# Depthwise convolution in even and odd tokens on TensorE, with taps and selection rounds dealt anew, in a fused transformer block

### What does this kernel compute?

```python
DSA_TOPK_MAX = 256
def causal_depthwise_conv(x, w, b):
    width = w.shape[0]
    y = lax.conv_general_dilated(x, w[:, None, :], (1,), [(width - 1, 0)],
        dimension_numbers=('NWC', 'WIO', 'NWC'), feature_group_count=x.shape[-1])
    return y + b
def dsa_attention(q, k, v, qi, ki, wi, rel_bias):
    n_sel = min(DSA_TOPK_MAX, seq // 4)
    ...
        _, sel = lax.top_k(isc, n_sel)
    ...
def odd_mixer(h, w_in, dw_w, dw_b, ln_g, ln_b, q_norm, k_norm, w_out, rel_bias):
    glu, q, k, v, qi, ki, wi = _split(h @ w_in, ODD_SPLITS)
    ca, cg = jnp.split(glu, 2, axis=-1)
    c = ca * jax.nn.sigmoid(cg)
    c = causal_depthwise_conv(c, dw_w, dw_b)      # 31 taps, 512 channels
    c = jax.nn.silu(layer_norm(c, ln_g, ln_b))
    q = head_rms(q, q_norm); k = head_rms(k, k_norm)
    yd = dsa_attention(q, k, v, qi, ki, wi, rel_bias)
    return jnp.concatenate([c, yd], axis=-1) @ w_out
```

### What does the change do?

The operands of a convolution on TensorE are laid out by the parity of the token: for a group of 64 channels, the even tokens stand on one half of the partitions and the odd ones on the other (268 columns each). A 128x128 block then has up to two entries per column and computes even and odd outputs of 64 channels at once, with 256 columns where there were 512. A unit's eight blocks are four steps of two tokens for two channel groups; n units hold 8n - 1 taps. ScalarE writes the high part in two instructions of 64 partitions, VectorE the low part in two; one parity of each group is then moved to the other partitions by four DMAs of ScalarE's queue. Operands of tiles 2 and 3 are made at the fourth slot of the round before. The units of one convolution accumulate in one PSUM bank and VectorE adds the result once, in four instructions of 64x256, where it added each unit in one of 128x512. TensorE has 15, 23, 15, 15 taps in place of 16, 24, 16, 16; VectorE has 56 in place of 52.

```diff
@@ -33,20 +34,21 @@
 BUCKETS = 32
 TAPS = 4
 DW_TAPS = 31
-TE_TAPS = (16, 24, 16, 16)
+CONV_UNITS = (2, 3, 2, 2)
+TE_TAPS = [KT * n - 1 for n in CONV_UNITS]
 VE_TAPS = [DW_TAPS - n for n in TE_TAPS]
 LRU_C = 8.0
 GLU_FIRST = 2
 ROWS_AFTER = {m: (0, 2, 0, 2) for m in range(2, 8)}
 FIRST_ROW = {m: sum(sum(ROWS_AFTER[k]) for k in range(2, m)) for m in ROWS_AFTER}
-IDX_TAPS = (3, 3, 3, 3, 3)
-ROW_TAPS = {4: 2}
+IDX_TAPS = (3, 3, 3, 3, 4)
+ROW_TAPS = {4: 2, 5: 2, 6: 2, 7: 2}
 ROW_ROUNDS = {4: 3, 5: 4, 6: 4, 7: 5}
-CONV_ROUNDS = (5, 5)
-PAIR_ROUNDS = ((4, 3, 3, 3, 3, 1), (2, 2, 1, 0, 0))
-PAIR_TAPS = ((1, 1, 0, 0, 0, 0), (2, 2, 2, 4, 4), (4, 4, 4, 4, 3))
-TAP_ORDER = [*[(0, TE_TAPS[0] + k) for k in range(VE_TAPS[0])], (1, TE_TAPS[1]), (1, TE_TAPS[1] + 1), (2, TE_TAPS[2]), (3, TE_TAPS[3]),
-             *[(1, TE_TAPS[1] + k) for k in range(2, VE_TAPS[1])], *[(j, TE_TAPS[j] + k) for j in (2, 3) for k in range(1, VE_TAPS[j])]]
+CONV_ROUNDS = (3, 4)
+PAIR_ROUNDS = ((4, 3, 3, 3, 3, 1), (3, 3, 2, 0, 0))
+PAIR_TAPS = ((1, 1, 0, 0, 0, 0), (2, 1, 1, 3, 3), (4, 4, 4, 4, 4))
+TAP_ORDER = [*[(j, TE_TAPS[j] + k) for j in (0, 1) for k in range(VE_TAPS[j])], (2, TE_TAPS[2]), (3, TE_TAPS[3]),
+             *[(j, TE_TAPS[j] + k) for j in (2, 3) for k in range(1, VE_TAPS[j])]]
 SKEW = 640
 COPIES = 8
 
...
+JOINED = {ODD_START + first + c for first, n in zip([IDX_IN + GLU_IN] + [b + 3 for b in ODD_BASE[:3]], CONV_UNITS) for c in range(1, n)}
+LAST_OF = []
+BANK = []
+for _n in range(NUNITS):
+    if _n in JOINED:
+        LAST_OF[-1] = _n
+    else:
+        LAST_OF.append(_n)
+    BANK.append((len(LAST_OF) - 1) % 2)
+
+
+def bank(n):
+    return BANK[n]
+
+
+def units_ahead(n):
+
+    g = next(g for g, last in enumerate(LAST_OF) if last >= n)
+    return LAST_OF[g - 2] + 1
...
+        def phases_of(x):
+
+            return x.rearrange("p (n o) -> p o n", o=2)
+
+        def phase_rows(buf, j, g):
+
+            at = j % 2 * 2 * T + g * PHASE
+            return buf[g * HALF:(g + 1) * HALF, at:at + 2 * PHASE].rearrange("p (o n) -> p o n", n=PHASE)
+
+        def taken_rows(j, g):
+
+            return c_pad[j][g * HALF:(g + 1) * HALF, 0:2 * PHASE]
...
-                if not is_first:
-                    pe.wait_ge(unit_read, n - 1)
-
-            def blocks(s, ks, rhs_hi, rhs_lo, nk=KT, wait=None):
+                if not is_first and n not in JOINED:
+                    pe.wait_ge(unit_read, units_ahead(n))
...
+            def conv_blocks(j, c, n, ks):
+
+                s, ps, lo = n % 2, ps_unit[:, bank(n), :], lo_of_unit[0]
+                for k in ks:
+                    w, g = slice(k * P, (k + 1) * P), k % 2
+                    y, x = slice(g * TH, (g + 1) * TH), j % 2 * 2 * T + 2 * g * PHASE + KT // 2 * c + k // 2
+                    pe.matmul(ps[:, y], w_hi[:, s, w], a_hi[:, x:x + TH], start=(c, k) == (0, 0), stop=False, skip_group_check=True)
+                    pe.matmul(ps[:, y], w_hi[:, s, w], a_lo[:, x:x + TH], start=False, stop=False, skip_group_check=True)
+                    mm = pe.matmul(ps[:, y], lo[:, w], a_hi[:, x:x + TH], start=False, stop=c == CONV_UNITS[j] - 1 and k >= KT - 2,
+                                   skip_group_check=True)
+                return mm
+
             def conv_unit(j, c, n, norms_of=None):
 
                 start_unit(n)
                 if c == 0:
-                    pe.wait_ge(c_lo_done, j + 1)
-                at = j % 2 * 2 * T + KT * c
-                x, x_lo = lambda k: a_hi[:, at + k:at + k + T], lambda k: a_lo[:, at + k:at + k + T]
-                blocks(n % 2, range(KT // 2), x, x_lo)
+                    pe.wait_ge(c_lo_done, 2 * (j + 1))
+                    pe.wait_ge(c_moved, 64 * (j + 1))
+                conv_blocks(j, c, n, range(KT // 2))
                 if norms_of is not None:
                     head_ssq(norms_of)
-                blocks(n % 2, range(KT // 2, KT), x, x_lo).then_inc(unit_done, 1)
+                conv_blocks(j, c, n, range(KT // 2, KT)).then_inc(unit_done, 1)
...
+                    if u == 2:
+                        conv_moves(0)
...
+                conv_moves(1)
...
-                        if u == 1 and it in (1, 2):
-                            conv_high(it + 1)
+                        if u == 4 and it < 2:
+                            conv_high(it + 2)
                         if it:
                             attend(4 + it - 1, u, it == 1)
+                        if u == 0 and it in (1, 2):
+                            conv_moves(it + 1)
...
+                for g in range(2):
+                    act.activation(phase_rows(a_hi, j, g), phases_of(taken_rows(j, g)), ACT.Copy).then_inc(c_hi_done, 1)
+
+            def conv_moves(j):
+
                 at = j % 2 * 2 * T
-                act.activation(a_hi[:, at:at + T + DW_TAPS - 1], c_pad[j], ACT.Copy).then_inc(c_hi_done, 1)
+                act.wait_ge(c_hi_done, 2 * (j + 1))
+                act.wait_ge(c_lo_done, 2 * (j + 1))
+                if j:
+                    act.wait_ge(c_moved, 64 * j)
+                for buf in (a_hi, a_lo):
+                    for g in range(2):
+                        to, taken = slice((1 - g) * HALF, (2 - g) * HALF), slice(g * HALF, (g + 1) * HALF)
+                        act.dma_start(buf[to, at + 2 * g * PHASE:at + (2 * g + 1) * PHASE].bitcast(F32),
+                                      buf[taken, at + PHASE:at + 2 * PHASE].bitcast(F32)).then_inc(c_moved, 16)
...
             def conv_low(j):
-                at = j % 2 * 2 * T
-                w = slice(at, at + T + DW_TAPS - 1)
-                dve.wait_ge(c_hi_done, j + 1)
-                dve.tensor_tensor(a_lo[:, w], c_pad[j], a_hi[:, w].bitcast(F32), ALU.subtract).then_inc(c_lo_done, 1)
+                for g in range(2):
+                    dve.wait_ge(c_hi_done, 2 * j + g + 1)
+                    dve.tensor_tensor(phase_rows(a_lo, j, g), phases_of(taken_rows(j, g)), phase_rows(a_hi, j, g).bitcast(F32),
+                                      ALU.subtract).then_inc(c_lo_done, 1)
 
             def conv_add(j, c, n):
 
+                if c < CONV_UNITS[j] - 1:
+                    return
                 dve.wait_ge(unit_done, n + 1)
                 dve.wait_ge(dw_done, taps[0])
-                dve.tensor_tensor(cv[j], cv[j], ps_unit[:, n % 2, :], ALU.add).then_inc(unit_read, 1)
+                for g in range(2):
+                    rows = slice(g * HALF, (g + 1) * HALF)
+                    for o in range(2):
+                        y = cv[j][rows, :].rearrange("p (n o) -> p o n", o=2)[:, o, :]
+                        add = dve.tensor_tensor(y, y, ps_unit[o * HALF:(o + 1) * HALF, bank(n), g * TH:(g + 1) * TH], ALU.add)
+                add.then_inc(unit_read, CONV_UNITS[j])
                 dve.wait_ge(unit_read, n + 1)
...
-                        if u == 1 and it in (1, 2):
-                            conv_low(it + 1)
+                        if u == 4 and it < 2:
+                            conv_low(it + 2)
...
-    for k in range(TE_TAPS[i]):
-        units[k // KT, np.arange(P), k % KT, np.arange(P)] = w[k, i * P:(i + 1) * P]
+    c = np.arange(HALF)
+    for m, g, p, q in itertools.product(range(KT // 2 * CONV_UNITS[i]), range(2), range(2), range(2)):
+        k = 2 * m + p - q
+        if 0 <= k < TE_TAPS[i]:
+            units[m // (KT // 2), p * HALF + c, m % (KT // 2) * 2 + g, q * HALF + c] = w[k, i * P + g * HALF + c]
```

More of the change, by code:

```diff
@@ L1 @@
+import itertools
 from contextlib import ExitStack
@@ L56 @@
 PIECE = PAIRS * P
+HALF = P // 2
+PHASE = TH + 12
 EVEN_IN = 5
@@ L70 @@
 OUT_UNITS = KT + 1
-CONV_UNITS = [n // KT for n in TE_TAPS]
 ODD_IN = [3 + n for n in CONV_UNITS[1:]] + [3]
@@ L414, in build @@
         spe_done = sem("spe_done")
-        table_mm = sem("table_mm")
+        single_done = sem("single_done")
         table_done = sem("table_done")
@@ L418, in build @@
         bias_landed = sem("bias_landed")
-        wi_turned = sem("wi_turned")
         wi_done = sem("wi_done")
@@ L436, in build @@
         c_lo_done = sem("c_lo_done")
+        c_moved = sem("c_moved")
         mean_mm = sem("mean_mm")
@@ L478, in out_base @@
             return UNIT_BASE[i + 1] - OUT_UNITS
-        ps_norm = ps_unit[:, (out_base(PHASES.index("odd")) + 1) % 2, :] if "odd" in PHASES else None
+        ps_norm = ps_unit[:, bank(out_base(PHASES.index("odd")) + 1), :] if "odd" in PHASES else None
         def late(i, d, of_late, of_unit):
@@ L501, in late_bank @@
                 return (ps_s, ps_t)[d // 2][:, d % 2, :]
-            return ps_unit[:, (whole_unit(i) if d == SPLIT_TILES else out_base(i) + d + 1) % 2, :]
+            return ps_unit[:, bank(whole_unit(i) if d == SPLIT_TILES else out_base(i) + d + 1), :]
         def gate_bank(j, which):
@@ L812, in start_unit, with blocks @@
                     lo_of_unit[0] = None
-                if not is_first:
-                    pe.wait_ge(unit_read, n - 1)
-            def blocks(s, ks, rhs_hi, rhs_lo, nk=KT, wait=None):
```

(56 more changed lines are left out.)

14 lines of the change are left out of this document (7 added, 7 removed).

### What did one profiled run look like?

One profiled execution on the slowest core, in us unless ns is written; L12 is line 12 of the kernel. 1 busy time (PEld: TensorE's weight loads), 2 busy tenths in 40 slices (PEclk: granted clock), 3 DMA queues, 4 the chain that ended last, 5 costly groups with the idle time before them and its releaser, 6 DMA issues.

```text
span 1926.0 us, 31445 instructions
## 1 busy us (share of the span) xinstructions
PE 1886.1 (98%) x11902; PEld 1674.0 (87%) x11902; DVE 1463.6 (76%) x2330; ACT 1020.9 (53%) x1640; POOL 193.2 (10%) x251
## 2 busy tenths in 40 slices
PE   7999999999999999999999999999999999999999
PEld 6899799888878899898889989887778779898997
DVE  8878477667779778597887948756988868687684
ACT  7546154477776455264644626455455766364451
POOL 1311010000001111010111101011111001011010
PEclk9999999999999999999999999999999999999999
DMA  7666862321136655462456646166765376565441
GB/s 240 171 168 181 132 180 67 110 77 55 59 109 173 168 155 149 145 175 101 132 164 163 171 132 180 51 151 161 170 148 132 83 202 172 152 179 159 133 116 66
DMA packets 94662, 271.18 MB, mean 141 GB/s; under 512 B 10568, under 2 KB 10824, under 8 KB 94512
## 3 DMA queue, kind: packets, MB, share of 16 engines
q1 hardware_dynamic: 63456, 201.22, 32.0%
q0 software_dynamic: 29232, 64.50, 19.5%
q10 hardware_dynamic: 1824, 3.44, 1.0%
HBM read 223.07 MB, written 2.28 MB: 117 GB/s over the span
## 4 chain that ended last, share of the span: by engine, by line
PE 84%; DVE 9%; ACT 3%; issue 2%; DMA 2%; ACTq 0%; DVEq 0%
PE ps_unit L797 12%; PE ps_unit L798 12%; PE ps_unit L799 12%; PE ps_y L861 6%; PE ps_y L863 6%; PE ps_y L862 6%; PE ps_s L861 4%; PE ps_s L863 4%; PE ps_s L862 4%; PE ps_t L861 4%; PE ps_t L863 3%; PE ps_t L862 3%; PE ps_s L797 1%; DMA raw<-w_stream_dram 1%; PE ps_s L798 1%
## 5 line engine op out<-in xcount | busy, mean ns | idle before, releaser
L1395 ACT ACTIVATE gw_hi<-gu 128x512 fp32r<-128x512 f32 (+1 forms) x400 | 319.0, 799 | 149.3 <-PE ps_s L863 68.7
L1929 DVE TENSOR_TENSOR gw_lo<-gu,gw_hi 128x512 fp32r<-128x512 f32 (+1 forms) x400 | 355.1, 901 | 51.5 <-ACT gw_hi L1395 38.0
L797 PE MATMUL ps_unit<-a_hi,w_hi 128*128 128x512 f32 x892 | 351.7, 394 | 9.6 <-DVE w_lo L1857 6.5
L798 PE MATMUL ps_unit<-a_lo,w_hi 128*128 128x512 f32 x892 | 348.7, 391 | 0.0
L799 PE MATMUL ps_unit<-a_hi,w_lo 128*128 128x512 f32 x845 | 329.7, 390 | 0.0
L1330 ACT ACTIVATE w_hi<-raw 128x1024 fp32r<-128x1024 f32 (+1 forms) x125 | 125.2, 1003 | 313.8 <-PE ps_unit L799 289.0
L797 PEld LDWEIGHTS ps_unit<-a_hi,w_hi 128*128 128x128 f32 x892 | 168.0, 188 | 49.2 <-DVE w_lo L1857 9.5
L798 PEld LDWEIGHTS ps_unit<-a_lo,w_hi 128*128 128x128 f32 x892 | 167.9, 188 | 33.0
L2062 DVE TENSOR_TENSOR t<-ps_unit,half 128x512 f32<-128x512 f32 x96 | 66.3, 691 | 169.7 <-PE ps_unit L799 169.2
L799 PEld LDWEIGHTS ps_unit<-a_hi,w_lo 128*128 128x128 f32 x845 | 159.1, 188 | 33.8
L861 PE MATMUL ps_y<-xu_hi,gw_hi 128*128 128x256 f32 x640 | 180.8, 282 | 5.1 <-ACT sqb L1399 5.1
(11 more groups left out here) (322 smaller groups left out, 4664.9 us busy)
## 6 DMA issues: line engine op xcount, KB each, us to landing
gu<-gu_stream_dram SPq DMA_DIRECT2D x176, 512.0 KB, 5.2
raw<-w_stream_dram SPq DMA_DIRECT2D x136, 512.0 KB, 3.4
gu<-gu_stream_dram SPq DMA_DIRECT2D x80, 256.0 KB, 3.1
gu<-gu_stream_dram POOLq DMA_DIRECT2D x80, 256.0 KB, 4.4
gu<-gu POOLq DMA_DIRECT2D x80, 256.0 KB, 3.3
w_lo<-raw POOLq DMA_DIRECT2D x28, 512.0 KB, 5.3
raw<-w_stream_dram SPq DMA_DIRECT2D x32, 384.0 KB, 3.8
w_lo_3rd<-raw POOLq DMA_DIRECT2D x15, 512.0 KB, 5.2
```

The costliest lines, as they stand in the source:

```text
L797: pe.matmul(ps, lhs_hi, rhs_hi, start=first, stop=False)
L798: pe.matmul(ps, lhs_hi, rhs_lo, start=False, stop=False)
L1395: act.activation(gw_hi[:, w, :], src, ACT.Copy).then_inc(gw_hi_done, 1)
L1929: dve.tensor_tensor(gw_lo[:, w, :], src, gw_hi[:, w, :].bitcast(F32), ALU.subtract).then_inc(gw_lo_done, 1)
```

### How fast was the old version?

| | before |
|---|---|
| median of three runs | 1924.87 us |
| the profiled execution | 1927.78 us |
| its span | 1926.0 us |
| TensorE busy | 1886.1 us (98%) |
| VectorE busy | 1463.6 us (76%) |
| ScalarE busy | 1020.9 us (53%) |
| GpSimd busy | 193.2 us (10%) |
| chain that ended last | TensorE 84%, VectorE 9%, ScalarE 3% |

### What was expected?

VectorE was taken to bound the stretch from 1355 to 1492 us: its work stays at 124 us, half or more of 12.5 us idling returns, so 137 us falls to about 129, 8 less, giving 1917 us (range 1909 to 1923).

### Did it help?

New time over old: 1.0045, so close to no change.

| | before | after |
|---|---|---|
| median of five runs | 1924.87 us | 1934.03 us (1931.95 to 1934.66) |
| ratio to before | | 1.0045 [1.0034, 1.0056] |
| the profiled execution | 1927.78 us | 1933.24 us |
| its span | 1926.0 us | 1931.4 us |
| TensorE busy | 1886.1 us | 1872.9 us |

(Before's median of five and of three runs is the same number.) The first half of the kernel is unchanged, but in the two traces the odd mixer starts some microseconds apart. So from here on its length is measured inside it, on VectorE, from the first product scaled for the gated unit to the first add of the layer norm. It is 211.1 us before and 220.5 us after: 9.4 us more, about as much as the two medians lie apart (9.2 us).

The account below looks back on a forecast made before the run.

Parts of the forecast that it names:

- the sum: Forecast for 1355 to 1492 us: VectorE's work stays at 124 us, its idling shrinks, and the stretch falls to about 129 us.
- TensorE and VectorE are both full where the convolutions run, and VectorE decides: From 1355 to 1492 us, TensorE is busy 133.8 and VectorE 124.5 of 137.0 us; what VectorE allows sets the gain.
- TensorE loses 26 us of work: In the nine convolution units, 216 products at 0.114 in place of 0.233 us save 26 us; TensorE needs about 108 of 137.
- Half or more of VectorE's 12.5 us of idling come back: From 1355 to 1492 us, 8.3 us of the idling are waits for ScalarE, itself waiting on TensorE's units; 8 us less.
- VectorE's own work stays at 124 us in the stretch: From 1355 to 1492 us: three taps fewer -2.3 us, sixteen smaller adds +0.6, four splits for two +1.4.
- The seven taps moved ahead: Ahead of 1355 us VectorE is busy only 26.4 of 35 us, so they should fit, at some tenths.
- The strongest way to the other side: Short convolution units outrun their weights, TensorE stalls and its clock falls: 10 us of losses less the gain, 1927 us.
- The direction: Whole kernel: faster, chance 0.80; no change 0.14, slower 0.06.

### Why was the prediction wrong?

I forecast 1917 us, with 0.80 for faster; the kernel took 1934.03 us, 9.2 us more than before, and lies outside the range of 1909 to 1923.

The main cause, and the step that failed first, is a cost that the sum put at nothing: the time that ScalarE's sequencer needs to issue the change's copies between partitions. Four copies in a row held it for 3.7 us (1408.07 to 1411.76) and 2.9 us (1457.22 to 1460.10), ahead of `q_hi`, the high part of the queries, for which VectorE, busy nearly all of the time there, waits. These two waits went from 3.7 to 9.6 us together. With nothing changed but the queue, the copies issued by GpSimd and not by ScalarE, the kernel took 1928.94 us (ratio to before 1.0013 in place of 1.0045) and the waits were 1.9 us each at most again. With such copies from ScalarE's queue added to the kernel before (and the operands of two tiles made earlier, as in the change), it took 1931.55 against 1925.95 us.

The loss can be added up inside the mixer, on VectorE, between the first product scaled for the gated unit and the first add of the layer norm: 211.1 us before, 220.5 after. 2.8 us are lost ahead of the last gated product, 1.8 us are more work of VectorE behind it, and 4.8 us are more idling there, which are 5.9 us of longer waits for `q_hi` less about 1 us that other waits give back.

Point by point:

- **TensorE and VectorE are both full where the convolutions run, and VectorE decides.** Right, and more than I took it. The kernel before with half the convolution's columns on TensorE, and so its saving alone, took 1925.73 against 1925.95 us: some 25 us less of work for one engine (an estimate at full clock; its busy time fell by 16.6 us between 1355 and 1492 us, at a granted clock of 0.92 to 0.98), nothing for the kernel.
- **TensorE loses 26 us of work.** Right by the pace of its products at full clock: they start every 0.12 us in place of 0.23, which makes some 25 us (the 0.114 us of the sum was that of the feed-forward stage). But the idle engine then runs slower: its granted clock was 0.92 over 1352 to 1498 us, 1.00 before, and in a unit where it was 0.50 the same products started every 0.21 us. After 3.9 us without a product it stood at 0.50, the 1.2 GHz level, from 1443 to 1446 us. This cost nothing that the runs can show: with the copies on GpSimd's queue, VectorE's added work left out and the clock still at 0.94 in that stretch, the kernel took 1924.52 us.
- **Half or more of VectorE's 12.5 us of idling come back, since ScalarE waits on TensorE's units.** This is the step that failed in the gain. VectorE's waits for `q_hi` and `k_hi` (3.7 and 2.1 us) were the same to the tenth with half the columns. ScalarE did wait for finished units, but where VectorE waited for these two, ScalarE was working on a tile that VectorE had itself just written. From the last gated product to the layer norm VectorE idled 12.4 us before and 11.3 us in the changed kernel with the copies on GpSimd's queue: about 1 us came back, where 6 us or more were forecast. With the copies on ScalarE's queue it idled 17.2 us.
- **VectorE's own work stays at 124 us in the stretch.** Nearly: from the last gated product to the layer norm it was busy 123.1 us in place of 121.4, mostly because two selection rounds that used to run ahead of that product now ran behind it. The prices were right: sixteen adds of 64x256 took 420 ns each where 0.42 us was estimated, and a split of 64x536, of which there are twice as many, took 707 ns where one of 128x542 took 712.
- **The seven taps moved ahead cost only tenths.** Wrong. I read the room from a mean: 26.4 of 35 us busy. But from 1340 to 1360 us VectorE was already busy 17.7 of 20 us, and about there six of the taps arrived: the last gated product was scaled 2.8 us later than before, counted from the first, and two rounds were pushed behind it. No run puts only these taps back. The run that left out 6 us of VectorE's added work took away one of them, three later taps and the doubled splits: the mixer's part fell by 4.9 us and the kernel to 1931.25 us. So VectorE's added work as a whole is the second cause, somewhat over a third of the loss by the ratios (1.0045 to 1.0028), with intervals that touch; how much of it is due to where the taps went stays open.
- **The strongest way to the other side, weights that arrive late for short units.** The time named for it, 1927 us, was nearer, but the mechanism was another. TensorE did wait for the high part of its weights (3.2 and 1.2 us) and 0.9 us for a low part. With the copies on GpSimd's queue these waits were still there (3.0, 1.2 and 1.2 us) while VectorE's waits for `q_hi` were back at those of before, so they cost nothing that shows.
- **The direction** was wrong because the gain was put on an engine off the path, and two costs were on it: issues that ScalarE's busy time does not count, and work added to VectorE, whose room I had read from a mean.

### What carries over to other kernels?

Price a DMA issue as an instruction of the engine that issues it (here 0.5 to 1.5 us each on ScalarE's queue, four in a row up to 3.7 us), and look who waits behind it in program order. ScalarE's busy share does not count its issues (GpSimd's does: 202.1 us in place of 193.7 with the sixteen copies), so find them in the timeline of that engine's queue; a queue that nobody waits for can take them, even if they land later there. When two engines are both full, halve the work of one in a throwaway kernel before building on it: if nothing moves, only the other one's work and waits are worth changing. Before moving work to a roomier stage, read that stage in slices as short as the work between two of its hand-overs.

### What did the runs show of the hardware that was not expected?

- Four DMA issues of 67 KB copies within the on-chip memory, on ScalarE's queue, took 0.47, 1.34 and then 1.83 us for two. The first overlapped with ScalarE's last activations, and the later ones did not. Over all sixteen issues the median was 0.54 us (`a_hi`) and 0.63 us (`a_lo`), so the later ones here were slow. In the kernel before with such copies added, the last two at the same place took 3.09 us. The same four from GpSimd's queue took 1.29 and 1.24 us for two each. The Trainium skill, "Perfetto Trace Analysis", section "DMA Instruction — HWDGE (DVE, Sync)", says that a span of such an issue holds a wait for a lock on the descriptor generator and its use, and not the movement of the data; the trace agrees in that the issue's span ended before the copy landed, and no run here separates lock from use.
- Halving the partitions of a VectorE or ScalarE instruction did not shorten it. With the same layout by parity, 64x536 in the changed kernel took 707 ns on VectorE and 690 ns on ScalarE, and 128x536, where one instruction did both groups, took 710 and 682:

```profile
L2537 DVE TENSOR_TENSOR a_lo<-c_pad,a_hi 128x536 fp32r<-128x536 f32 x4 | 2.8, 710 | 2.0 <-ACT a_hi L1855 2.0
L1855 ACT ACTIVATE a_hi<-c_pad 128x536 fp32r<-128x536 f32 x4 | 2.7, 682 | 0.0
```

  Splitting a tile by channel group doubled that work. The layout itself cost ScalarE a little: 128x542 in token order took 642 ns.
- TensorE, busy 122.4 of 146 us in place of 133.8 of 137, was granted a mean clock of 0.92 in place of 1.00. Its products of 256 columns started every 0.12 us from 1436.3 to 1438.8 us at a clock of 1.00 (2.4 GHz) and every 0.21 us from 1424.8 to 1427.0 us at 0.50 (1.2 GHz). The kernel after in steps of 3 us (window, length, busy us and instructions of TensorE, its weight loads, VectorE, ScalarE and GpSimd, then the granted clock, the DMA share and GB/s):

```profile
1440.00:1443.00 3.00, 0.00 (x0) 0.00 (x0) 2.93 (x10) 2.35 (x7) 0.00 (x0) 0.75 0.86 164
1443.00:1446.00 3.00, 2.98 (x13) 2.96 (x14) 2.90 (x7) 2.98 (x4) 0.86 (x1) 0.50 0.41 116
1446.00:1449.00 3.00, 3.00 (x10) 2.32 (x9) 2.82 (x7) 1.11 (x3) 0.00 (x0) 0.61 1.01 224
1449.00:1452.00 3.00, 3.00 (x15) 2.46 (x14) 2.68 (x5) 0.22 (x1) 0.00 (x0) 1.00 0.06 10
```

  TensorE had no product for 3.9 us up to 1443.02 us; from 1443 to 1446 us it was busy 2.98 us at a clock of 0.50, and from 1449 us on it had 1.00 again. So here a part of the saving on TensorE was taken back by its own clock.
